# Mixing the second half of the tokens between the gathered expert rows of the first half

## The diff under test

Only the first 512 tokens are mixed ahead of the gathers (`EARLY = 1`). For the second 512 the same products are cut into 46 jobs of 8 blocks each (a branch job holds both branches of one output block). They are placed, together with the turns and the attention in halves of four heads, at quarters of the units 6 to 29, and run in native fp32 with unsplit weights. Queries and gates go to device memory and come back. The ring has eleven slots up to row 496 and sixteen from there on. Turns and heads 0 and 1 of the first group stand between its mixer and unit 0; the second group's heads are asked in units 30 to 37. The helpers that every engine has for its share of a job (`late`) follow the same places.

```diff
-GROUPS = SEQ // GROUP
+EARLY = 1
...
-RING = 16
+RING = 11
+EXTRA = 5
+WIDE_FROM = 496
...
+PLACES = 4
+L_Q = 0
+L_K = L_Q + WB
+L_V = L_K + 1
+L_GU = L_V + 1
+L_GV = L_GU + WB
+L_GATE = L_GV + GT
+L_BRANCH = L_GATE + 2 * KO
+L_OUT = L_BRANCH + KO
+L_ALL = L_OUT + 2 * GT
+EVICTS = 4
+TURN_PLACE = 6 * PLACES
+HALF_PLACE = 12 * PLACES
+HALF_STEP = 5
+H2_TURN_PLACES = (113, 114, 116, 117)
+def job_places():
+    places = [unit * PLACES + p for unit in range(7, 11) for p in (0, 1, 2)]
+    places += [11 * PLACES, 11 * PLACES + 1]
+    places += [unit * PLACES + p for unit in range(12, 20) for p in (0, 2)]
+    places += [89, 90, 91, 92, 94, 96, 98, 100]
+    places += [104, 105, 106, 108, 109, 110, 112, 113]
+    return places
+JOB_PLACES = job_places()
+JOB_AT = {place: job for job, place in enumerate(JOB_PLACES)}
+def ring_slots():
+    slots = [n % RING for n in range(WIDE_FROM)]
+    order = list(range(RING, RING + EXTRA)) + [n % RING for n in range(WIDE_FROM, WIDE_FROM + RING)]
+    slots += [order[n % (RING + EXTRA)] for n in range(UNIT_ROWS - WIDE_FROM)]
+    return slots
+SLOT_OF = ring_slots()
...
+    wide = [A_LATE, A_LATE + slot, A_BIAS, A_BIAS + slot, A_PAR + C_SINK]
+    m.rows = [at(f"row{s}", [P, slot], A_RING + s * slot if s < RING else wide[s - RING]) for s in range(RING + EXTRA)]
...
         def route_head(i):
 
-            return i + LEAD if 0 <= i < PH - LEAD else None
-
-        def route_turn(i):
-
-            return i - PH if PH <= i < PH + GT else None
-
-        def route_query(i):
-
-            first = PH + GT
-            return i - first if first <= i < first + 2 * PH else None
+            if 0 <= i < PH - LEAD:
+                return i + LEAD
+            if GT * PH - LEAD <= i < GT * PH - LEAD + PH:
+                return i + LEAD - GT * PH + PH
+            return None
+        def head_of(i):
+            t, h = divmod(i, PH)
+            return t // GT * PH + h
+        def direct(i):
+            return i // PH % GT == 0
...
+            def load_chunk(c):
+                sp.dma_start(late_stage[:, c % STAGES, :], weights[c if c < QKV_CHUNKS else c + SLOTS - QKV_CHUNKS]).then_inc(
+                    late_w_in[c % STAGES], 16)
+            def load_gates(m):
+                for br in range(2):
+                    sp.dma_start(mem.late_gates[:, m % 2, br, :], gates_out[br * KO + m]).then_inc(late_gates_in[m % 2], 16)
+            def late(g):
+                j = job_before(g)
+                if j is not None:
+                    sp.wait_ge(late_done, j + 1)
+                    if L_GV <= j < L_GATE - 1:
+                        pass
+                    elif j == L_GATE - 1:
+                        for c in range(L_GATE, L_GATE + STAGES):
+                            load_chunk(c)
+                    elif j + STAGES < L_OUT:
+                        load_chunk(j + STAGES)
+                    if j < L_K:
+                        sp.wait_ge(late_taken, j + 1)
+                        sp.dma_start(q_out[j], late_evict[:, j % EVICTS, :]).then_inc(evict_stored[j % EVICTS], 16)
+                    if L_GATE <= j < L_BRANCH:
+                        sp.wait_ge(late_taken, j + 1)
+                        sp.dma_start(gates_out[j - L_GATE], late_evict[:, (j - L_GATE) % EVICTS, :]).then_inc(
+                            evict_stored[(j - L_GATE) % EVICTS], 16)
...
+                    head = route_head(i)
+                    if head is not None:
+                        store_scores(head)
+                        if (head + WQ_BUFFERS) % PH >= WQ_BUFFERS:
+                            load_wq(head + WQ_BUFFERS)
+                    if i + LEAD < UNITS and not direct(i + LEAD):
+                        load_scores(i + LEAD)
...
                     if n == 0:
-                        pool.wait_ge(product_done, FINAL * N_ALL + N_OUT)
-                    elif n == 4:
-                        pool.wait_ge(product_done, GROUPS * N_ALL)
-                    elif n == 12:
-                        pool.wait_ge(h2_stored, 16 * TILES)
-                    elif n == 14:
-                        pool.wait_ge(x2_stored, 16 * TILES)
-                    elif n >= RING:
-                        pool.wait_ge(row_free, n - RING + 1)
+                        pool.wait_ge(product_done, N_ALL)
+                    elif n == 9:
+                        pool.wait_ge(h2_turned_done, GT)
+                        pool.wait_ge(h2_stored, 16 * GT)
+                    elif n == WIDE_FROM:
+                        pool.wait_ge(late_x2_stored, 16 * GT)
+                        pool.wait_ge(late_h2_ready, GT)
+                    elif n >= RING and LAST_USER[n] is not None:
+                        pool.wait_ge(row_free, LAST_USER[n] + 1)
...
-                    if final and m < 2:
-                        turn_h2(2 * m)
-                        turn_h2(2 * m + 1)
-                    if final and m in (2, 3):
-                        ask(m - 2)
-                    if final and m == 4:
-                        match_keys(0)
-                    if final and m in (5, 6):
-                        ask(m - 3)
-                    if final and m == 7:
-                        match_keys(1)
...
-            for g in range(GROUPS):
...
+            for t in range(GT):
+                turn_h2(t)
+            for head in range(LEAD):
+                ask(2 * head)
+                ask(2 * head + 1)
+                match_keys(head)
...
+            def job(j):
+                if j < L_BRANCH:
+                    out = late_bank[j % 2]
+                    if j == 0:
+                        pe.wait_ge(late_hT_ready, GT)
+                        pe.wait_ge(query_taken, 2 * PH)
+                    if j >= 2:
+                        pe.wait_ge(late_taken, j - 1)
+                if j == L_V:
+                    w = block_of(j, "p (k m) -> p k m", k=KO)
+                    for t in range(GT):
+                        for k in range(KO):
+                            last = pe.matmul(out[:, t * P:(t + 1) * P], late_hT[:, k, t * P:(t + 1) * P], w[:, k, :],
+                                             start=(k == 0), stop=(k == KO - 1))
+                elif L_GV <= j < L_GATE:
+                    t = j - L_GV
+                    for c in range(GT):
+                        w = block_of(L_GV + c, "p (k m) -> p k m", k=2)
+                        for k in range(2):
+                            last = pe.matmul(out, late_hT[:, 2 * c + k, t * P:(t + 1) * P], w[:, k, :],
+                                             start=(c == 0 and k == 0), stop=(c == GT - 1 and k == 1))
+                elif j < L_BRANCH:
+                    w = block_of(j, "p (k m) -> p k m", k=KO)
+                    for k in range(KO):
+                        last = pe.matmul(out, w[:, k, :], late_hT[:, k, :], start=(k == 0), stop=(k == KO - 1))
+                elif j < L_OUT:
+                    m = j - L_BRANCH
+                    if m == 0:
+                        pe.wait_ge(late_taken, L_BRANCH)
+                        pe.wait_ge(late_gated, GT)
+                        pe.wait_ge(half_taken, 2 * GT)
+                    if m >= 2:
+                        pe.wait_ge(late_merged_ready, m - 1)
+                    w = block_of(j, "p (b k m) -> p b k m", b=2, k=WB)
+                    for br, src in enumerate((late_attnT, late_gmlpT)):
+                        for k in range(WB):
+                            last = pe.matmul(late_bank[m % 2 * 2 + br], w[:, br, k, :], src[:, k, :],
+                                             start=(k == 0), stop=(k == WB - 1))
+                else:
+                    half, t = divmod(j - L_OUT, GT)
+                    if j == L_OUT:
+                        pe.wait_ge(late_merged_ready, KO)
+                    if half == 1:
+                        pe.wait_ge(late_added, t + 1)
+                    pe.wait_ge(late_out_w_in[half], 16)
+                    for k in range(KO):
+                        last = pe.matmul(late_bank[t], late_merged[:, k, t * P:(t + 1) * P], mem.late_out_w[half][:, k, :],
+                                         start=(k == 0), stop=(k == KO - 1))
+                last.then_inc(late_done, 1)
...
+            def half_step(a, r):
+                t, hf = divmod(a, 2)
+                heads, parts, cols = halves(t, hf)
+                if r == 0:
+                    pe.wait_ge(late_taken, L_V + 1)
+                    pe.wait_ge(late_q_in, 16 * (t + 1))
+                    if a > 0:
+                        pe.wait_ge(half_taken, a)
+                    for b in range(WB):
+                        last = pe.matmul(half_logits[:, b, :], mem.late_q[parts, b, :], kT[parts, t * P:(t + 2) * P],
+                                         start=True, stop=True)
+                    last.then_inc(half_logits_done, 1)
...
+            def late(g):
+                if TURN_PLACE <= g < TURN_PLACE + GT:
+                    late_turn(g - TURN_PLACE)
+                if g in JOB_AT:
```

(173 more changed lines are left out.)

456 lines of the change are left out of this document (319 added, 137 removed).

## The computation

```python
h = rmsnorm(x, mix_norm_w)
q, k, v, gu, gv, gate_a, gate_b = split(h @ w_in)            # 512, 128, 128, 512, 512, 1024, 1024 columns
y_a = sliding_window_gqa(q, k, v, rel_bias, sinks) @ w_branch_attn   # a tile sees itself and the tile before
y_b = chunked_spatial_gating(gelu(gu), gelu(gv), ...) @ w_branch_gmlp
x = x + (sigmoid(gate_a) * y_a + sigmoid(gate_b) * y_b) @ w_out
h2 = rmsnorm(x, ffn_norm_w)
q = (h2 @ w_q).reshape(S, 8, 256)                            # 8 heads
s1, s2 = q[..., :128] @ keys_1.T, q[..., 128:] @ keys_2.T    # 128 scores each
v1, i1 = top_k(s1, 16); v2, i2 = top_k(s2, 16)
top_s, pos = top_k(all 256 sums v1 + v2, 16); idx = i1 * 128 + i2 at pos; gate = softmax(top_s)
act = gelu(einsum('thkd,td->thk', u_tab[idx], h2)) * gate
x = x + einsum('thk,thkd->td', act, v_tab[idx])
return rmsnorm(x, final_norm_w)
```

## Baseline

| what | before |
|---|---|
| time, median of 3 | 3425.64 us |
| the profiled execution: its own time | 3427.39 us |
| the profiled execution: span | 3425.6 us |
| mean granted TensorE clock | 0.949 |
| busy: PE, DVE, GpSimd, ACT | 82%, 67%, 42%, 16% |
| first gather issued | 672.8 us |
| first dot product of a row | 686.5 us |
| DMA, whole span | 1192.77 MB, 348 GB/s |
| chain of waits: DMA, PE, DVE | 44%, 37%, 14% |

### Its profile

One profiled execution on the slowest core, in us unless ns is written; L12 is line 12 of the kernel. 1 busy time (PEld: TensorE's weight loads), 2 busy tenths in 40 slices (PEclk: granted clock), 3 DMA queues, 4 the chain that ended last, 5 costly groups with the idle time before them and its releaser, 6 DMA issues.

```text
span 3425.6 us, 25247 instructions
## 1 busy us (share of the span) xinstructions
PE 2820.2 (82%) x7958; PEld 1426.0 (42%) x7958; DVE 2307.4 (67%) x5613; ACT 559.1 (16%) x1113; POOL 1447.3 (42%) x1120
## 2 busy tenths in 40 slices
PE   8999999989977797777778887777777777777777
PEld 6777877744433333333333333233233233233322
DVE  1464164466776777666667787777777777777775
ACT  3332332211111111111011111111111111111110
POOL 3334332343454443344334454454444444444442
PEclk9999999999999998888889999999999999999999
DMA  4222413399999999999999999999999999999995
GB/s 156 90 95 88 163 65 112 134 423 421 421 421 420 420 421 384 373 401 378 384 367 412 413 420 420 421 421 421 421 421 421 421 420 421 421 421 420 419 414 245
DMA packets 191958, 1192.77 MB, mean 348 GB/s; under 512 B 20552, under 2 KB 36176, under 8 KB 58576
## 3 DMA queue, kind: packets, MB, share of 16 engines
q0 software_dynamic: 147456, 1073.81, 75.8%
q1 hardware_dynamic: 44368, 117.35, 9.4%
HBM read 1171.14 MB, written 19.93 MB: 348 GB/s over the span
## 4 chain that ended last, share of the span: by engine, by line
DMA 44%; PE 37%; DVE 14%; issue 4%; ACT 1%; POOL 0%; SPq 0%; DVEq 0%; ACTq 0%; POOLq 0%
DMA rows<-in_experts,index 39%; PE banks L880 18%; DMA scores<-key_scores 5%; PE banks L649 5%; PE banks L706 4%; PE banks L707 4%; PE banks L708 4%; DVE rows L1365 3%; DVE diag L1342 1%; DVE ind L1161 1%; DVE ind L1154 1%; DVE rest L1155 1%; DVE val L1158 1%; PE banks L662 1%; DVE val L1151 1%
## 5 line engine op out<-in xcount | busy, mean ns | idle before, releaser
L880 PE MATMUL banks<-rows,diag 128*128 128x512 f32 x4096 | 1945.6, 628 | 560.2 <-DVE diag L1342 560.1
L601 POOL DMA_INDIRECT rows<-in_experts,index x1024 | 1222.5, 1194 | 1483.7 <-PE banks L880 1392.2
L1365 DVE CUSTOM_DVE_ANT_0 rows<-rows,hcur 128x1024 f32<-128x1024 f32 x1024 | 1227.7, 1223 | 472.2 <-DMA rows<-in_experts,index 443.1
L880 PEld LDWEIGHTS banks<-rows,diag 128*128 128x128 f32 x4096 | 790.5, 199 | 1699.0 <-issue 864.1
L1063 ACT ACTIVATE gelu<-dots 128x2 f32<-128x2 f32 x512 | 102.5, 203 | 2200.5 <-DVE dots L1365 2200.5
L582 POOL TENSOR_TENSOR w_low<-stage,w_high 128x1024 fp32r<-128x1024 f32 x92 | 224.6, 2442 | 447.6 <-ACT w_high L939 447.6
L1342 DVE TENSOR_SCALAR diag<-params,gelu,gate 128x128 f32<-128x128 f32 x1024 | 307.0, 343 | 23.7 <-ACT gelu L1063 23.7
L649 PE MATMUL banks<-h2T,wq 128*128 128x512 f32 x512 | 224.0, 592 | 0.0
L706 PE MATMUL banks<-hT_high,w_high 128*128 128x512 f32 x400 | 161.8, 404 | 0.3 <-PE banks L708 0.3
L707 PE MATMUL banks<-hT_low,w_high 128*128 128x512 f32 x400 | 158.4, 396 | 0.0
L708 PE MATMUL banks<-hT_high,w_low 128*128 128x512 f32 x400 | 158.1, 395 | 0.0
(11 more groups left out here) (162 smaller groups left out, 1962.1 us busy)
## 6 DMA issues: line engine op xcount, KB each, us to landing
stage<-in_weights SPq DMA_DIRECT2D x76, 512.0 KB, 3.3
wq<-in_w_query SPq DMA_DIRECT2D x16, 1024.0 KB, 16.7
rows<-in_experts,index POOLq DMA_INDIRECT x1024, 28.7
stage<-in_w_out SPq DMA_DIRECT2D x16, 512.0 KB, 3.7
scores<-key_scores SPq DMA_DIRECT2D x56, 128.0 KB, 7.2
x<-in_x SPq DMA_DIRECT2D x8, 512.0 KB, 7.0
guv<-in_x SPq DMA_DIRECT2D x8, 512.0 KB, 4.2
merged_branches<-guv SPq DMA_DIRECT2D x8, 512.0 KB, 7.2
```

The source lines that it names most:

```text
L601: pool.indirect_dma_start(out=rows[:, s, :], out_offset=None, in_=experts_in, in_offset=bass.IndirectOffsetOnAxis(ap=mem.index[:, i % INDE ...
L880: last = pe.matmul(y[i // PH % 2][:, c, :], mem.diag[:, n % DIAGS, :], rows[:, n % RING, D + c * GROUP:D + (c + 1) * GROUP], start=False, ...
L1365: last = dve.tensor_tensor_reduce(out=u, in0=u, in1=hcur[:, t % 2, :], scale=1.0, scalar=0.0, op0=ALU.mult, op1=ALU.add, accum_out=mem.dot ...
```

## Forecast, written ahead of the run

The gathers were taken to bound the kernel from about 690 us on; 3426 - 305 + 98 + 70 + 50 - 40 gave about 3300 us, put at 3290, range 3210 to 3375 us.

## Measured

Run time went down by 6.6%.

The kernel takes 3201.01 us (median of 4, 3196.8 to 3202.13) where it took 3425.59 (median of 4): a ratio of 0.9342, 95% interval 0.9328 to 0.9357, 224.6 us less. The trace of the kernel after is that of its fastest execution (3196.8 us), so that the two traced spans, 3425.6 and 3195.0 us, lie 230.6 us apart, 6 us more than the medians. The range of the prediction ended at 3210 us.

What follows compares the result with a forecast made beforehand.

Steps and rivals of the forecast that it cites:

- Main cause of the outcome: Start of the gathers: after one mixed group instead of two, queue full near 380 us, 305 us earlier.
- The second mixer's own bytes: Gather stage: the second mixer's weights, gates, queries and residual rows add about 41 MB, 98 us at 421 GB/s.
- The wait for stored scores: Second group's queries: they lose their wait for stored scores on DVE, which returns about 40 us.
- PE sets the pace of the units with two or three products of the second mixer: Units 7 to 28: about 50 us of PE each against 40 of row transfer, 70 us beyond the added bytes.
- eleven slots cost 50 us: Ring of gathered rows: eleven slots hold 27 us of transfers, so PE pieces of 7 to 14 us empty the queue.
- +120: Gather stage: the 70 us for PE's pace and the 50 us for the emptied queue, taken together.
- The strongest way to a slower kernel: First 31 units: eleven slots and in-order waits stretch each from 40 to 53 us, ending near 3450 us; slower 0.04.

## Looking back

### Why the prediction was wrong

The direction was right and the size was not: 3290 us was forecast, with a range down to 3210, and 3201 us were measured. A unit is what is done for one tile of 128 tokens and one head: 16 gathered rows, 1 MB each. Full rate is 421 GB/s, the rate of the gathers where nothing disturbs them.

- **Main cause of the outcome.** The gathered rows, 1073.81 MB and so 2550 us at full rate, no longer wait for the second group's mixer: the first gather is issued at 371.3 us in place of 672.8, 301.5 us earlier. The forecast was 305 us, from 45 to 50 us of exposed turns, queries and routing behind the last addition near 327 us; that addition started at 330.0 us. This step held.
- **The second mixer's own bytes.** Forecast 41 MB and 98 us, measured 36.7 MB (1150.77 where the gather stage had moved 1114.09), which are 87 us at full rate. This step held.
- **The wait for stored scores.** The prediction gave 40 us back for it. In the kernel before, 645 us at 388 GB/s were 50 us short of full rate while VectorE waited 165.9 us for such loads. With nothing changed but the order, so that the load of stored scores goes ahead of the store of new ones and the load of query weights, these units ran at 421 GB/s and the kernel took 3394.2 us in place of 3426.4. Only 32 us came back, because that kernel moved its later rows at 413 GB/s in place of 421, for a reason that isn't known. The kernel after has no such stretch, so by this estimate nearer 50 than 32 us of its gain come from this, and they have nothing to do with mixing between rows.
- **The step that failed: PE sets the pace of the units with two or three products of the second mixer, by 70 us beyond the added bytes.** It measured about 16. With every one of the 46 late jobs (the second mixer's products, 6.87 us of PE each) cut to an eighth (a branch job to a quarter), some 275 us of work, the kernel took 3188.7 us, 12.3 us less. The prediction set PE's 50 us for each unit against the 40 us of the rows' transfer alone. But the mixer's bytes travel in the same units. In the five units with the most products (7 to 11) 237 us at 399 GB/s are 94.6 MB, 18.9 MB a unit, 44.9 us at full rate, where the unit took 47.5 with PE busy for 235.8 of 237 us. The bytes had been charged once already; only the 2.6 us above them was PE's, 12.4 us in the five units. In units 12 to 19, at 417 GB/s, it was 3.5 us. PE's part was also taken too high: 1.90 us a row was busy time over the whole kernel, with low clock and with rows that came singly in it, and in these units a row took 1.72 us.
- **The other term that failed: eleven slots cost 50 us.** The first seven units ran at 414 GB/s with eleven slots and at 422 with sixteen, 5 us short of full rate in 312 us. The prediction read 28.7 us from issue to landing as time that a row needs; it was mostly queueing, and fell to 16.7 us with eleven slots. The mechanism exists all the same: with ten slots the kernel took 3217.7 us and with nine 3262.9. Eleven is nearly enough in these units. In units 20 to 30 the slots may be part of 18 us that stay unexplained, so the term is about 5 us, and 23 at most.

The ledger in measured terms: -301.5 for the start, +87 for bytes, -50 for the scores, and +39 for what the four stretches of units 0 to 30 fall short of full rate (5.2, 12.4, 3.5 and 18.0 us). That is -225, where the medians differ by -224.6 and the traced executions by -230.6. In place of the +39 the prediction had put +120. Those 81 us are most of the 98 by which its sum (3299 us) missed; 10 more are the scores and 11 the bytes, less 3.5 us for a start that came later than forecast. The bytes and PE don't add: taking the products away and the chunk bytes away (15.6 MB) brought 12.3 and 11.6 us alone and 50.1 together, because PE and the transfers need nearly equal time in units 7 to 19, and relief of one leaves the other.

The strongest way to a slower kernel was put as units of 53 us, by in-order waits and short slots. The stretch with the most products ran at 47.5 us a unit, and a single unit, number 23, took more than 53 (54.8 us). VectorE's longest wait for anything of the late mixer was 13.2 us, once, for gates coming back from memory.

What stays open: units 20 to 30 took 45.8 us each, and still 45.3 with both cuts. 406 GB/s over 504 us is 204.6 MB, 486 us at full rate, so some 18 us go there in which the DMA engines' share is 1.00 all the same. Traffic that fills the engines at a lower rate, the wait for the gates, and the slots (ten in place of eleven cost 9.6 us in these units) are all possible. No experiment took the reload of the gates away, and none had more slots.

### What to carry to other kernels

When work is moved under a transfer-bound stage, add up each engine and the transfers unit by unit, with the moved work's own bytes in the same unit, and charge the greater of the two sums, not both. When the two sums are close, a cut of one alone brings almost nothing, and only the pair shows what binds. Where the transfers bind, read each stretch's rate against the full rate: the difference, as time, is what everything else costs there, and it can be compared with the sum term by term. Don't judge a ring by issue-to-landing times, which grow with the ring (12.2, 16.7 and 27.1 us with nine, eleven and sixteen slots). Compare what its slots hold (2.49 us each) with the pieces that hold up their release (here 13.7 us of queries at a time), and take a slot away to see on which side of the knee it stands.

### What the runs showed of the hardware

- **Work taken off PE lowered its clock.** In the same 237 us the granted clock was 1.00, which is 2.4 GHz throughout, with PE busy for 235.8 us. It was 0.94, which is part of the time at 1.2 GHz, with the late products cut away and PE busy for 182.1 us. In the kernel before, the 59 us unit with PE standing still for 20 us at a stretch shows 0.80 and the unit behind it, busy throughout, 1.00; with those waits gone the stretch from 1440 to 1800 us rose from 0.88 to 0.97. The Trainium skill's page "TensorE: Matmul & The Clock Gate", in the section "HAM oscillation — how this bites in real kernels", describes a kernel in which PE falls back to the lower of its two clocks during waits for DMA; by that rule, the trace agrees.
- **A product that fills an idle hole of PE adds less busy time than its own length.** With the late jobs cut, PE had 638 records fewer, 319 block products or 274 us at 0.86 us each, but its busy time fell only from 2825.6 to 2633.1 us. The products for the rows, which were the same, took 1896.0 us before the cut and this after it:

```profile
L1191 PE MATMUL banks<-row,diag 128*128 128x512 f32 x4096 | 1966.9, 631 | 516.3 <-DVE diag L1676 516.0
```

  Part of that is the clock. Part is that records overlap when they come one behind another (592 ns long, 429 ns apart) and don't when rows come singly.
- **Gathered rows ran at 421 GB/s** from HBM into the core's memory, with DMA engines busy throughout (share 1.01), on one core. The Trainium skill's page "DMA: Bandwidth & Descriptors", section "Specifications", names 435 GB/s as the fabric's ceiling and about 358 GB/s as HBM's limit for one core. Here, with one core running, 421 GB/s lie above the second, and the measurement decides.
- **A full share is not always the same rate.** From 1304 to 1808 us the DMA engines' share was 1.00 at 406 GB/s, with gates, weights and residual rows among the gathers, where a share of 1.01 had gone with 421. With the scores' load moved ahead in the kernel before, and nothing else changed, gathers of the same rows ran at 413 GB/s from 2600 to 3000 us, with a share of 1.01 too.
